# Five split buffers, a changed ring of raw buffers, and another order of VectorE's and ScalarE's work in a streaming-encoder block on eight cores

## The diff under test

There are five parts. (1) Five pairs of split buffers (`WS = 5`) and five `raw` buffers instead of four and seven; `raw_w`, which lies in the space of wh and wl, has ten instead of eight. (2) Two raw buffers for early use (`raw_e`, in the upper half of `kf`) which open once the first half of x has been split, and to which no unit behind k1 5 goes; the scratch space of the windowed means leaves `kf` for a tile of its own (`xw`), in the space of `dw` and its neighbours. (3) `ring` gets times at which low parts are written from a table (`LOW_AT`). (4) On TensorE, `stat()` moves from behind k0 5 to behind k0 4, the two gate products from behind k0 7 to behind k1 0, own_turn("u1") ahead of pool 0, and the second head group's scores ahead of outp; o0's units lie two by two behind k0 4 to 7. (5) On ScalarE and VectorE, `lows(name, j)` does the splits that `after` does but does not wait for TensorE; the gate rows, `o_rows(0)`, the k convolutions, `weights_high`, `weights_low` and `q_rows(1)` stand at other places, and the loop over x splits one unit ahead instead of as many as `splits_at` gives.

```diff
-K0_OWN = {5: [("o0", 0), ("o0", 1), ("o0", 2)], 6: [("o0", 3), ("o0", 4), ("o0", 5)], 7: [("o0", 6), ("o0", 7)]}
+K0_OWN = {_i: [("o0", 2 * _i - 8), ("o0", 2 * _i - 7)] for _i in range(4, 8)}
...
-RAW, RAW_G, RAW_K, RAW_N, RAW_X, RAW_P, RAW_M, RAW_W = 7, 4, 4, 3, 7, 6, 3, 8
-WS = 4
+RAW, RAW_E, RAW_G, RAW_K, RAW_N, RAW_X, RAW_P, RAW_M, RAW_W = 5, 2, 4, 4, 3, 7, 6, 3, 10
+WS = 5
...
+E_LAST = UNIT["k1", 5]
+LOW_AT = {("pool", 0): UNIT["u1", 3] + 3, ("pool", 1): UNIT["u1", 3] + 3, ("x", 0): UNIT["outp", 0] + 3}
+LOW_AT.update({("x", _i): UNIT["x", _i - 1] + 2 for _i in range(1, 8)})
+def low_at(u):
+    n = SPLIT_UNITS.index(u)
+    return LOW_AT.get(UNIT_ORDER[u], SPLIT_UNITS[n - WS] + 3 if n >= WS else 1)
...
-        slot = min(range(len(free)), key=lambda s: (free[s], -1 if last[s] is None else last[s]))
+        slots = [s for s in range(len(free)) if s not in short or u <= E_LAST]
+        slot = min(slots, key=lambda s: (free[s], -1 if last[s] is None else last[s]))
...
                 elif kind == 1:
+                    sp.wait_ge(xo_ready, 1)
+                    sp.wait_ge(sq_ready, KT // 4)
+                    sp.wait_ge(xl_ready, KT // 2)
...
+            def lows(name, j):
+                upto(splits_at(UNIT[name, j]))
...
-                upto(min(j + 1, WS))
+                upto(min(j + 1, 6))
...
             for i in range(8):
-                upto(splits_at(UNIT["x", i]))
+                upto(min(SPLIT_UNITS.index(UNIT["x", i]) + 2, len(SPLIT_UNITS)))
                 if i >= 2:
                     act.wait_ge(unit_done, UNIT["v1", i - 2] + 1)
```

More of the change, by code:

```diff
@@ L134, in ring @@
         last[slot] = u
[L135 to L139, removed]
+        free[slot] = low_at(u) if split(u) else u + 1
     return out
-RAW_RING = ring(range(UNITS), FREE_AT)
+RAW_RING = ring(range(UNITS), FREE_AT, range(RAW, RAW + RAW_E))
 W_RING = ring(SPLIT_UNITS, [0] * WS)
@@ L307, in raw_of @@
             s = RAW_RING[u][0]
-            for tile, count in zip((raw, raw_g, raw_k, raw_n, raw_x, raw_p), KINDS):
+            for tile, count in zip((raw, raw_e, raw_g, raw_k, raw_n, raw_x, raw_p), KINDS):
                 if s < count:
@@ L923, in _ @@
             act.preload_act_table_set("silu_and_others")
+            k_silu(3)
             q_silu(0)
-            after("k1", 5)
-            after("k1", 6)
+            lows("k1", 6)
+            lows("k1", 7)
             own_copy("q1")
             own_copy("u0")
-            upto(splits_at(UNIT["u1", 3]))
-            weights_high(0)
             k_silu(4)
+            lows("u1", 3)
+            q_silu(1)
             pooled_high(0)
-            q_silu(1)
             k_silu(5)
@@ L937, in _ @@
             pooled_high(1)
-            after("pool", 0)
             k_silu(7)
-            after("pool", 1)
+            lows("pool", 0)
+            weights_high(0)
+            lows("outp", 0)
+            weights_high(1)
             act.preload_act_table_set("sigmoid_and_others")
@@ L1133, in o_rows @@
                    .then_inc(own_read, 1)
-            after("k0", 5)
+            lows("k0", 4)
             dve.wait_ge(row_ready, 1)
@@ L1139, in _ @@
             window_rows(0)
+            lows("k0", 5)
             window_rows(1)
-            after("k0", 6)
+            lows("k0", 6)
             window_rows(2)
-            after("gates", 0)
+            lows("gates", 0)
+            window_rows(3)
+            dve.wait_ge(unit_done, GATES + 1)
             dve.tensor_tensor(gsb[:, :], psB[0:4 * H, 2 * S:3 * S], row[0:4 * H, :], ALU.mult).then_inc(gate_sb, 1)
-            window_rows(3)
-            upto(splits_at(UNIT["k0", 7]))
+            lows("k0", 7)
             k_scale(0)
+            lows("k1", 0)
+            k_conv(0)
+            lows("q0", 0)
+            o_rows(0)
             dve.wait_ge(gate_f, 1)
@@ L1153, in _ @@
             link(dve.tensor_scalar(ga[:, 0:S], psB[0:H, S:2 * S], par[0:H, C_BIAS:C_BIAS + 1], None, ALU.add))
-            k_conv(0)
-            upto(splits_at(UNIT["k1", 0]))
+            lows("k1", 1)
             dve.wait_ge(gate_x, 1)
@@ L1283, in _ @@
             weigh(1, 1)
+            weights_low(0)
+            lows("outp", 0)
             weights_low(1)
@@ L1290, in _ @@
             for i in range(8):
-                after("x", i)
+                upto(min(SPLIT_UNITS.index(UNIT["x", i]) + 2, len(SPLIT_UNITS)))
+                dve.wait_ge(unit_done, UNIT["x", i] + 1)
                 if i >= 2:
```

87 lines of the change are left out of this document (44 added, 43 removed).

## The program it belongs to

```python
xn = rms_norm(x, g_mix_pre);  q, k, v, o, gi, gf, u = split(xn @ w_in)       # 1024 columns each, gates 8 + 8
q, k = silu(causal_conv4(q)), silu(causal_conv4(k))
cell = mlstm(q, k, v, gi + b, log_sigmoid(gf + b))    # 8 heads x 128: scores q.k, weights exp(gate row sums), sum over v
h_ml = sigmoid(o) * rms_norm(cell) * g_mlstm
h_pool = grouped_linear(windowed_mean(u, widths 2, 4, 8, 16) - u) * scale
h = x + rms_norm(concat(h_ml, h_pool) @ w_out)
h = h + rms_norm(relu(rms_norm(h) @ w_ff1)**2 @ w_ff2)      # D_FF = 8192
out = h + rms_norm((p @ w_ple_proj) * sigmoid(rms_norm(h) @ w_ple_gate))
```

## Baseline

| what | value |
|---|---|
| median of 3 runs | 813.49 us (813.2 to 816.6) |
| the profiled execution, its own time | 814.31 us |
| its span, first to last instruction, on the slowest core (core 0) | 812.6 us |
| spans of the 8 cores | 801.0 to 812.6 us |
| busy share of the span: TensorE, VectorE, ScalarE, GpSimd | 81%, 26%, 15%, 1% |
| moved by DMA | 223.65 MB, mean 275 GB/s |
| mean granted TensorE clock | 0.948 |

### Its profile

One profiled execution on the slowest core, in us unless ns is written; L12 is line 12 of the kernel. 1 busy time (PEld: TensorE's weight loads), 2 busy tenths in 40 slices (PEclk: granted clock), 3 DMA queues, 4 the chain that ended last, 5 costly groups with the idle time before them and its releaser, 6 DMA issues.

```text
span 812.6 us, 7555 instructions; the slowest of 8 cores (801.0 to 812.6 us)
## 1 busy us (share of the span) xinstructions
PE 655.2 (81%) x3150; PEld 324.5 (40%) x3150; DVE 210.9 (26%) x322; ACT 124.0 (15%) x177; POOL 5.9 (1%) x13
## 2 busy tenths in 40 slices
PE   7799759999573599999987777677777777778986
PEld 7575446677442478654321212112111111113623
DVE  5916973534633251114000000000000000001313
ACT  5710322431330220112000000000000000000211
POOL 0100000000000000000000000000000000000000
PEclk9989779999776699999999999999999999999999
DMA  8732636556532999999999999999999999999993
GB/s 249 255 104 91 240 109 207 181 188 254 178 132 95 317 341 328 300 339 320 345 324 341 332 324 345 320 346 319 349 311 351 323 338 338 329 338 329 338 325 114
DMA packets 64801, 223.65 MB, mean 275 GB/s; under 512 B 9208, under 2 KB 9464, under 8 KB 64768
## 3 DMA queue, kind: packets, MB, share of 16 engines
q1 hardware_dynamic: 64768, 223.17, 82.5%
HBM read 222.62 MB, written 0.52 MB: 275 GB/s over the span
## 4 chain that ended last, share of the span: by engine, by line
DMA 48%; PE 39%; DVE 8%; issue 2%; ACT 1%; SPq 1%; DVEq 0%; ACTq 0%
DMA raw<-stream 24%; PE psB L576 10%; DMA raw_g<-stream 7%; DMA raw_w<-stream 5%; DMA raw_p<-stream 5%; PE psA L432 4%; PE psA L433 4%; PE psA L434 4%; PE psA L576 3%; DMA raw_n<-stream 2%; DMA raw_k<-stream 2%; PE psA L591 2%; PE psA L489 2%; DVE wl L1043 2%; PE psA L597 1%
## 5 line engine op out<-in xcount | busy, mean ns | idle before, releaser
L1362 DVE SCALAR_TENSOR_TENSOR qf<-psA,rowp 128x256 f32<-128x256 f32 x16 | 6.8, 424 | 324.8 <-PE psA L591 324.8
L432 PE MATMUL psA<-xx,wh 128*128 128x512 f32 x128 | 54.2, 424 | 15.4 <-DVE wl L1043 15.4
L994 ACT ACTIVATE hs<-psA 128x512 f32<-128x512 f32 x16 | 9.6, 598 | 334.3 <-PE psA L576 334.3
L1043 DVE TENSOR_TENSOR wl<-raw,wh 128x1024 fp32r<-128x1024 f32 x35 | 42.1, 1221 | 50.8 <-ACT wh L832 50.5
L433 PE MATMUL psA<-xx,wh 128*128 128x512 f32 x128 | 52.8, 412 | 0.0
L434 PE MATMUL psA<-xx,wl 128*128 128x512 f32 x128 | 52.4, 409 | 0.0
L832 ACT ACTIVATE wh<-raw 128x1024 fp32r<-128x1024 f32 x35 | 36.2, 1052 | 69.9 <-DMA raw<-stream 42.9
L432 PE MATMUL psA<-ph,wh 128*128 128x512 f32 x64 | 27.9, 436 | 22.9 <-ACT yt L952 15.2
L576 PE MATMUL psB<-raw_w,qf 128*64 128x512 f32 x116 | 30.4, 613 | 8.9 <-DMA raw_w<-stream 8.5
L432 PEld LDWEIGHTS psA<-xx,wh 128*128 128x128 f32 x128 | 25.4, 199 | 27.4 <-DVE wl L1043 18.7
L576 PE MATMUL psA<-raw,zf 128*64 128x512 f32 x88 | 23.4, 613 | 10.8 <-DMA raw<-stream 10.7
(11 more groups left out here) (269 smaller groups left out, 870.9 us busy)
## 6 DMA issues: line engine op xcount, KB each, us to landing
raw<-stream SPq DMA_DIRECT2D x126, 512.0 KB, 13.5
raw_x<-stream SPq DMA_DIRECT2D x70, 512.0 KB, 18.5
raw_w<-stream SPq DMA_DIRECT2D x57, 512.0 KB, 18.6
raw_p<-stream SPq DMA_DIRECT2D x42, 512.0 KB, 18.8
raw_g<-stream SPq DMA_DIRECT2D x35, 512.0 KB, 18.8
raw_k<-stream SPq DMA_DIRECT2D x32, 512.0 KB, 18.6
raw_n<-stream SPq DMA_DIRECT2D x24, 512.0 KB, 18.8
scratch<-stream SPq DMA_DIRECT2D x14, 512.0 KB, 18.9
```

The lines of the kernel that those rows point to most:

```text
L432: pe.matmul(out, a[0], b[0], start=first, stop=False)
L994: act.activation(hs[:, c % 2, :], psA[:, S * (c % 2):S * (c % 2 + 1)], ACT.Copy).then_inc(hs_ready, 1)
L1043: dve.tensor_tensor(lo_of(u), raw_of(u), hi_of(u).bitcast(F32), ALU.subtract).then_inc(low_ready, 1)
L1362: link(dve.scalar_tensor_tensor(out=r, in0=hidden_tile(c), scalar=0.0, in1=over_tiles(rowp[:, 1, :], NT), op0=ALU.max, op1=ALU.mult))
```

## On the chip

The kernel now needs 3.7% less time.

The changed kernel takes 784.52 us (median, 783.44 to 785.81, 4 runs); the kernel before took 815.02 beside it (813.2 to 816.6, 4 runs). The ratio is 0.9627, with a 95% interval of 0.9596 to 0.9658: **30.5 us faster** (28 to 33), where 37.5 were forecast (813.5 to 776); 784.52 lies half a us inside the upper end of the forecast range, 785. Some executions of every kernel here are slower, with a lower granted clock on one die, and all ratios in this document are of the others.

What follows compares the result with a forecast made beforehand. The weight stream sets the end: x7 done, plus 295 unloaded units at 1.57 us, plus a tail. 42.2 gained at x7 less 3.1 for buffers gives 39.1, so 774.4, put at 776 with hand-offs; range 768 to 785.

Steps and rivals of the forecast that it cites:

- hand-offs: Many new hand-offs of a tenth or so each, for which 774.4 was raised to 776.
- Window rows at 46.4: VectorE's window rows, ahead of k1 0, were to begin at 46.4 instead of 59.8.
- The two readings of the start: Sum of squares done at 42.4 if VectorE's loss moves with GpSimd's operation, 44.6 by the row alone; 43.0 taken.
- Step "k0's end": VectorE from window rows to `k_scale`: 34.3 us with 9.8 idle for serial loads; `k_scale` at 80.7, k1 0 at 81.4.
- k1 0 and k1 1: TensorE from k1 0 through k1 1, without the 8.45 us wait: ends at 102.6 instead of 120.53, 17.9 gained.
- the step to q1 7: TensorE's units k1 1 to q1 7: 77.0 us without a wait, ending at 179.6.
- Step "Pooling": From q1 7 at 179.6, ten unit loads, splits and q_rows, pool 1 done at 214.4; the gain shrinks to 13.3.
- Step "To x1": Scores 3.7, outp 8.8 and x0 5.9 after pool 1: x1 begins at 232.8, not 272.86, 40.1 gained.
- Rival 4: TensorE's clock stays high through pool, scores and outp: 771, and 2 less if k1 0 is warm; chance 0.06 below 768.
- The term for two buffers: Two fewer open buffers when x7 ends, first `raw_w` unit 118 instead of 120: a cost of 3.1 us.
- The general rule: Anything ahead of x7's end counts one for one in the kernel's time.
- Rivals 1 to 3: Serial loads eat the k-unit gain (794, 0.18) or run slower than before (833, 0.04); stream doesn't fill (784, 0.07).

Runs made afterwards that it cites:

- e7: Changed kernel with the pooling units' splits late on VectorE and ScalarE, behind q_rows(1) and k convolutions on VectorE; ratio 0.9476 to the kernel before.
- e5: Changed kernel with one `raw_n` buffer instead of three, so two fewer open buffers; ratio 0.9646 to the kernel before.
- e11: Changed kernel with both score units put behind outp, where the kernel before has them; ratio 0.9728 to the kernel before.
- e1: Kernel before, with ScalarE and VectorE splitting only one unit ahead in the token loop; ratio 0.9970.
- e4: Changed kernel without its table of when split buffers come free, so x0, x1 and v0 0 share one buffer again; ratio 0.9900 to the kernel before.
- e10: Changed kernel with VectorE's window-row splits later, pooling splits late, and the second score unit between outp 3 and 4; ratio 0.9431 to the kernel before.
- e8: Changed kernel with 48 idle TensorE products ahead of the turn before pool 0; ratio 0.9589 to the kernel before.

## Looking back

### Why the prediction came out 8.5 us short

Of the 8.5 us, 1.5 are the kernel before, whose median beside it was 815.02 for 813.49; the gain fell short by 7.0. The prediction's sum had 39.1 and 776 allowed 1.6 for hand-offs; the spans gained 30.9, so the sum itself was 8.2 too high, 7.4 of it at x7 and 0.8 behind.

**Right.** The end is set by x7 and the stream behind it. Window rows at 46.4 (46.46). No wait ahead of k1 1. The units k1 2 to q1 7 without a wait (76.95). x1 without a wait: x1 follows x0, 5.6 us after 234.6. A wait of about 15 ahead of pool 0 (13.52). The first `raw_w` load directly behind x7, and the stream idle just ahead of it (a DMA share of 0.63 from 280.00 to 293.20). The 333 GB/s.

**The two readings of the start.** VectorE's slow pair of scalings again stands beside GpSimd's operation (28.58, 3.48 us where the pairs around it take 1.41, with GpSimd from 28.96), earlier than before, and VectorE then waited 2.95 for k0 5. The time lost went along with GpSimd's operation and was hidden. That is what the Trainium skill's rule, that the two exclude each other ("SBUF — State Buffer", "Who interferes with whom"), had made of it. The sum of squares ended at 43.0, the value taken between the two readings. No step depended on more than 2 us of that.

**Step "k0's end", mis-sized.** 9.8 us of idleness in the serial loads was 5.15 + 2.03 + 5.77 = 12.95. I gave each load 3.1 us, from one row. But k0 7's load, issued at 52.48, began to be split at 56.51, 4.0 us on, and q0 0's, issued at 65.98, at 70.63, 4.65 on. `k_scale` came at 83.34 for 80.7, and k1 0 at 84.16 for 81.4: **+2.8**. The loads right behind these two, at 52.85 and 66.36, don't explain it, since the load of the earlier trace rows had two behind it and landed in 3.12:

```profile
79.49 1.28 SPq L374 DMA_DIRECT2D raw<-stream  x3
```

What makes the difference stays open.

**k1 0 and k1 1** took 20.96 for 21.2, the step to q1 7 as said: q1 7 is done 2.5 late.

**Step "Pooling", mis-sized.** 34.8 forecast, 36.6 measured: **+1.8**. e7 shows that some 11 us of that stretch were order rather than the stream: VectorE stood 15.04 us for pool 0 while q_rows(1) and k_conv 5 to 7, with no such wait, were queued behind it. I priced this wait as a necessity.

**Step "To x1", the largest miss.** I put the scores at 3.7 us from the earlier trace rows and they took 7.07: **+3.4**, less 0.2 elsewhere. There they stood behind outp's 512-column products, at the high clock; in the changed kernel they stand behind pool's small ones, at 1.2 GHz: the clock had fallen in the pause ahead of pool 0 and nothing in between raised it. The price was of another place. The sum of these, 2.5 + 1.8 + 3.2, is the 7.4 us at x7 but for rounding. Rival 4 (a warm TensorE) did not come about: the granted clock was 0.73 in the pooling, for 0.75 before, and 0.50 in the scores. The term for two buffers, 3.1, lies within what e5 shows, 2.0 to 4.3.

**The general rule was too wide.** One for one holds from the changed kernel on (e7: x7 -11.1, time -12.3; e11 in the other sense: x7 +8.8, time +8.2). From the kernel before it does not: e1 took away the 15.19 us that the prediction calls the largest loss, moved x7 by 14.8 and the time by 2.4. The 34.8 at x7 counted because the same change kept the stream full from 182 to 220 us, and by e4 22 us of the gain hang on that.

**Rivals 1 to 3** did not come about: there was no TensorE wait in the k and q units. SyncE issued nothing for 22 us behind 205.67; the DMA share was 1.00 until 221.00 and 0.12 from there to 228.50, yet the stream was idle again ahead of x7 and the first `raw_w` load wasn't delayed, so nothing of it was paid.

### What to carry to other kernels

With a stream of fixed rate behind a stage, ask of each saving whether the stage or the stream's position limits it: look at whether the first load that the stage releases goes out at once and in a burst (after: ten in 5.89 us from 293.25, directly behind x7) or late and trickling (e1: eight in 13.70). Take a duration from a row that stands behind the same kind of work, since the granted clock can differ (3.65 and 2.00 us for the same products in e10). Compare profiles of one round, or take the ratio to a kernel that ran beside each. And before calling a wait for a load the price of a stage, see what is queued behind the waiting instruction and needs no load: moving it ahead gave the most here.

### What the hardware showed that was not expected

A stretch of small products did not raise the granted clock. In the changed kernel the clock fell in the pause ahead of pool 0 (1.00 until 198.60, 0.50 from 199.60). TensorE then ran from 210.16 to 225.71 without a pause, with products of 64 and 128 columns, and the clock was 0.50 all through; in outp's 512-column products behind them it was 0.50 until 228.00, 0.61 from there to 230.00 and 1.00 behind that. e10 shows it at both levels for the same products, 3.65 and 2.00 us. Small products at the high clock are less clear: in e8, 128-column idle products ran 10.98 us at 1.00, and the clock fell behind a pause of 2.01 us, in pool's products.

A load of 0.524 MB that stood first in the queue reached its split in 3.12 us in the kernel before and in 4.0 and 4.65 us in the changed one, each with one or two others issued right behind. No run here shows why they differ.
